# A two-layer encoder on one core: the last unit's down weights in four chunks, and expert rows gated by ScalarE and added by GpSimd

## What was changed

The two down pieces of the last unit are issued as four chunks each, chunk c of both experts before chunk c+1, each pair on a semaphore of its own (four semaphores of earlier use are taken over). The down product of the last unit goes chunk by chunk, with both halves of the columns in each, in place of half by half. For tiles 2 and 3 ScalarE multiplies each gathered row by its gate in place, GpSimd adds the two rows, and VectorE's `merge` is one addition. The order on VectorE becomes, in layer 0, merge 0, norm 0, merge 1, merge 2, norm 1, merge 3, norm 2, norm 3, and in layer 1 merge 0, merge 1, norm 0, merge 2, norm 1, merge 3, norm 2, norm 3.

```diff
--- before.py
+++ after.py
@@ -69,6 +69,7 @@
 
 
 IN_HALVES = (GATE, 0)
+IN_CHUNKS = [(DOWN, p) for p in range(NE) if first_unit(p) == LAST]
 
 
 def homes():
@@ -80,7 +81,8 @@
     for _, p, kind in sorted(later):
         free.sort()
         _, b, by, u = free.pop(0)
-        loads[b] += 2 if (by, u) == IN_HALVES else 1
+        if (kind, p) not in IN_CHUNKS:
+            loads[b] += 2 if (by, u) == IN_HALVES else 1
         home[kind, p] = (b, loads[b])
         refill.setdefault((by, u), []).append((kind, p))
         free.append((turn_in_program(kind, final_unit(p)), b, kind, final_unit(p)))
@@ -295,10 +297,14 @@
             return [sem(f"{name}_{i}") for i in range(n)]
 
 
-        sq_in, prm_in, tab_in, gatew_in = (sem(n) for n in ("sq_in", "prm_in", "tab_in", "gatew_in"))
+        sq_in, prm_in, gatew_in, xs_zeroed = (sem(f"{n}_or_chunk_of_last_down_weights_in") for n in (
+            "sq_in", "prm_in", "gatew_in", "xs_zeroed"))
+        tab_in = sem("tab_in")
+        last_down_in = [sq_in, prm_in, gatew_in, xs_zeroed]
+        before_chunks = [16, 16 * 11, 16 * 3, 16 * 4]
         wout_in, lnp_in = sem("wout_in"), sem("lnp_in")
         win_first = wv_in = sems("first_or_v_weights_in", 2)
-        zero_set, xs_zeroed = sem("zero_set"), sem("xs_zeroed")
+        zero_set = sem("zero_set")
         ring_in, masks_in = sems("ring_in", 2), sem("masks_in")
         half_gate = sem("first_gate_half_done")
         xg_in, buf_in = sems("xg_in", 2), [sems("weights_in0", BUFFERS), sems("weights_in1_or_x_or_win_in", BUFFERS)]
@@ -320,7 +326,8 @@
             "a_done", "tanh_done", "ratio", "ratio_sqrt", "scanned"))
         gelu_arg, gelu_sig, gelu_done = sem("gelu_arg"), sem("gelu_sig"), sem("gelu_done")
         lru_done, ret_var, ret_std, ret_done, retT_ps, retT_done = (sem(n) for n in (
-            "lru_done", "ret_var", "ret_std", "ret_done", "retT_in_psum", "retT_done"))
+            "lru_done", "ret_var_or_rows_gated", "ret_std_or_rows_paired", "ret_done", "retT_in_psum", "retT_done"))
+        rows_gated, rows_paired = ret_var, ret_std
         op_ps, op_used, op_added = sem("outproj"), sem("outproj_used"), sem("outproj_added")
         var_done, std_done, ln_done = sem("ln_var"), sem("ln_std"), sem("ln_done")
         ln_centred, ln_scaled = sem("ln_centred"), sem("ln_scaled")
@@ -463,7 +470,13 @@
                         if pieces:
                             sp.wait_ge(done[L], count)
                         for piece, p in pieces:
-                            load(L, piece, expert_at[p], HOME[piece, p][0])
+                            if (piece, p) not in IN_CHUNKS:
+                                load(L, piece, expert_at[p], HOME[piece, p][0])
+                        for c in range(NF):
+                            for piece, p in pieces:
+                                if (piece, p) in IN_CHUNKS:
+                                    sp.dma_start(weights(L, HOME[piece, p][0], piece)[:, c, :],
+                                                 expert(wdl, L, expert_at[p])[:, c, :]).then_inc(last_down_in[c], 16)
                 sp.wait_ge(table_done, 2 * L + 2)
                 rounds = sp.value_load(tbl[0:1, T_ROUNDS:T_ROUNDS + 1], min_val=0, max_val=ROUNDS)
                 with sp.Fori(0, ROUNDS, 1) as r:
@@ -813,6 +826,20 @@
                     for c in range(NF):
                         last = pe.transpose(ps[:, 6, c * P:(c + 1) * P], hid[:, c:FE:NF], ident)
                     last.then_inc(hidT_ps[L], 1)
+
+                def last_down():
+
+                    pe.wait_ge(hidT_done[L], LAST + 1)
+                    pe.wait_ge(y_copied[L], LAST * 2)
+                    for c in range(NF):
+                        pe.wait_ge(last_down_in[c], before_chunks[c] + 16 * len(IN_CHUNKS) * (L + 1))
+                        for half in range(2):
+                            for a, n, p in strips(LAST):
+                                last = pe.matmul(ps[a:a + n, 2 + half, :], hidT[:, c, a:a + n],
+                                                 home(DOWN, p)[:, c, half * 512:(half + 1) * 512],
+                                                 start=(c == 0), stop=(c == NF - 1))
+                            if c == NF - 1:
+                                last.then_inc(down_mm[L], 1)
 
                 def down(u):
                     arrived(DOWN, u)
@@ -873,7 +900,7 @@
                 rounds = pe.value_load(tbl[0:1, T_ROUNDS:T_ROUNDS + 1], min_val=0, max_val=ROUNDS)
                 copies = pe.value_load(tbl[0:1, T_COPIES:T_COPIES + 1], min_val=2 * NU, max_val=2 * (NU + MAXX))
                 turn_hidden(LAST)
-                down(LAST)
+                last_down()
                 pe.wait_ge(h_scaled, L + 1)
                 with pe.Fori(0, ROUNDS, 1) as r:
                     with pe.If(r < rounds):
@@ -1252,6 +1279,13 @@
                             sigmoid(j + NU)
                             store(j + NU, 0, (j + NU // 2) * 16)
 
+            def gate_rows(L, t):
+
+                act.wait_ge(gathered[t], (L + 1) * 32)
+                for k in range(2):
+                    row = Yg[L][t // 2][:, 2 * (t % 2) + k, :]
+                    nc.scalar.activation(row, row, ACT.Copy, scale=gts[:, t, k:k + 1]).then_inc(rows_gated, 1)
+
             norm_std(0, 0)
             norm_std(0, 1)
             turn_copies(1, 0)
@@ -1268,7 +1302,9 @@
                     act.wait_ge(v_ps, k + 1)
                     copy(v1[:, t, (k % 2) * 512:(k % 2 + 1) * 512], ps[:, k, :]).then_inc(v_done, 1)
 
+            gate_rows(0, 2)
             norm_std(1, 0)
+            gate_rows(0, 3)
             turn_copies(2, 0)
             norm_std(1, 1)
             norm_std(1, 2)
@@ -1376,8 +1412,11 @@
             turn_copies(3, 3, (1,))
             norm_std(2, 3)
             moe(1)
+            gate_rows(1, 2)
             for t in range(NT):
                 norm_std(3, t)
+                if t == 0:
+                    gate_rows(1, 3)
                 if t < NT - 1:
                     act.wait_ge(ln_centred, t + 1)
                     nc.scalar.activation(h[:, t, :], h[:, t, :], ACT.Copy, scale=col("rst1", t, 1)).then_inc(ln_scaled, 1)
@@ -1722,9 +1761,14 @@
 
                 def merge(t):
 
-                    dve.wait_ge(gathered[t], (L + 1) * 32)
                     if t == 0:
                         dve.wait_ge(h_scaled, L + 1)
+                    if t >= 2:
+                        dve.wait_ge(rows_paired, HR + 2 * L + t - 1)
+                        v.tensor_tensor(h[:, t, :], Yg[L][t // 2][:, 2 * (t % 2), :], h[:, t, :], ALU.add
+                                        ).then_inc(merged, 1)
+                        return
+                    dve.wait_ge(gathered[t], (L + 1) * 32)
                     done(v.scalar_tensor_tensor(h[:, t, :], Yg[L][t // 2][:, 2 * (t % 2), :], gts[:, t, 0:1], h[:, t, :],
                                                 ALU.mult, ALU.add))
                     v.scalar_tensor_tensor(h[:, t, :], Yg[L][t // 2][:, 2 * (t % 2) + 1, :], gts[:, t, 1:2], h[:, t, :],
@@ -1744,18 +1788,17 @@
                     elif t == NT - 1:
                         shift(t, ln_centred)
 
+                merge(0)
                 if L == 0:
-                    merge(0)
+                    norm(0)
+                    merge(1)
+                else:
                     merge(1)
                     norm(0)
-                    merge(2)
-                    merge(3)
-                else:
-                    for t in range(NT):
-                        merge(t)
-                    norm(0)
-                for t in range(1, NT):
-                    norm(t)
+                for t in range(2, NT):
+                    merge(t)
+                    norm(t - 1)
+                norm(NT - 1)
 
             def add_mixer(L):
                 if L == 0:
@@ -2158,6 +2201,11 @@
                         pool.indirect_dma_start(Yg[L][t // 2][:, 2 * (t % 2) + k, :], None, xs,
                                                 bass.IndirectOffsetOnAxis(ap=dst[:, t, k:k + 1], axis=0)
                                                 ).then_inc(gathered[t], 16)
+                for t in (2, 3):
+                    pool.wait_ge(rows_gated, HR + 2 * (2 * L + t - 1))
+                    rows = Yg[L][t // 2]
+                    pool.tensor_tensor(rows[:, 2 * (t % 2), :], rows[:, 2 * (t % 2), :], rows[:, 2 * (t % 2) + 1, :],
+                                       ALU.add).then_inc(rows_paired, 1)
 
             moe(0)
             pool.wait_ge(v_done, 2 * NT)
```

## The program it belongs to

```python
def _moe(h, router_w, w_gate, w_up, w_down):
    ...
    def expert_block(args):
        xblk, e = args
        hid = jax.nn.silu(xblk @ w_gate[e]) * (xblk @ w_up[e])
        return hid @ w_down[e]

    yb = lax.map(expert_block, (xb, block_e)).reshape(P, D)
    y = jnp.zeros((T, D), h.dtype).at[buf_tok].add(yb * buf_gate[:, None].astype(yb.dtype))
    return y.reshape(B, S, D)
...
        y = _moe(h, router_w, moe_w_gate[layer], moe_w_up[layer], moe_w_down[layer])
        h = _layer_norm(DN_ALPHA * h + y, ln_w[layer, 1], ln_b[layer, 1])
```

## Where the time went without the edit

| what | value |
|---|---|
| median of three executions (lowest, highest) | 1251.62 us (1248.41, 1252.68) |
| span of the profiled execution | 1246.1 us |
| TensorE matmul busy | 1201.1 us, 96% |
| VectorE busy | 548.5 us, 44% |
| ScalarE busy | 213.7 us, 17% |
| GpSimd busy | 173.2 us, 14% |
| mean DMA rate | 237 GB/s |
| DMA rate, 1180 to 1215 us | 424 GB/s |
| granted clock of TensorE, 1180-1215 / 1215-1224 / 1224-1246 us | 1.00 / 0.81 / 0.92 |
| last VectorE instruction | starts at 1241.55 us, takes 1.28 us |

### Profiler output for the unedited kernel

The page is one execution under the profiler, slowest core; times in us unless marked ns, Lnnn a source line. Parts: engine busy times, 40 slices in busy tenths (PEclk is TensorE's granted clock), DMA queues, the critical chain, the costliest instruction groups (busy, mean ns, idle before and its releaser), DMA issues.

```text
span 1246.1 us, 14131 instructions
## 1 busy us (share of the span) xinstructions
PE 1201.1 (96%) x5555; PEld 575.6 (46%) x5555; DVE 548.5 (44%) x1066; ACT 213.7 (17%) x336; POOL 173.2 (14%) x132
## 2 busy tenths in 40 slices
PE   8999999899999998899999999999899899999987
PEld 4784474443333333444555555555454433333332
DVE  1885881763111112700655575557625723111107
ACT  0018300210000001112122212221112100000002
POOL 0002100003000002000222232223300022000013
PEclk9999999999999999999999999999999899999998
DMA  9900096399999999343222012200055899999994
GB/s 343 362 1 0 30 393 248 141 346 402 425 428 427 426 427 391 131 117 135 68 68 68 15 54 68 67 0 1 0 218 221 325 400 414 427 427 427 428 423 170
DMA packets 78547, 294.74 MB, mean 237 GB/s; under 512 B 6580, under 2 KB 46360, under 8 KB 65688
## 3 DMA queue, kind: packets, MB, share of 16 engines
q1 hardware_dynamic: 67904, 266.22, 54.3%
q0 software_dynamic: 4896, 17.83, 3.6%
q10 hardware_dynamic: 5688, 9.85, 2.1%
HBM read 271.34 MB, written 22.54 MB: 236 GB/s over the span
## 4 chain that ended last, share of the span: by engine, by line
PE 84%; DVE 7%; DMA 6%; issue 1%; ACT 0%; SPq 0%; DVEq 0%
PE ps L788 20%; PE ps L969 15%; PE ps L825 9%; PE ps L694 8%; PE ps L577 4%; PE ps L991 4%; PE ps L574 4%; PE ps L956 4%; DMA W<-moe_w_down 3%; DMA S<-moe_w_down 3%; PE ps L1021 2%; PE ps L562 2%; PE ps L742 2%; PE ps L845 1%; PE ps L665 1%; DVE S L2042 1%
## 5 line engine op out<-in xcount | busy, mean ns | idle before, releaser
L788 PE MATMUL ps<-W,S 128*64 128x512 f32 (+1 forms) x1200 | 272.7, 593 | 2.0 <-DMA W<-moe_w_up 0.9
L969 PE MATMUL ps<-hT,W 128*128 128x512 f32 x512 | 232.5, 593 | 0.7 <-ACT W L1099 0.7
L788 PEld LDWEIGHTS ps<-W,S 128*64 128x64 f32 (+1 forms) x1200 | 81.6, 123 | 132.6 <-issue 130.7
L788 PE MATMUL ps<-S 128*32 128x512 f32 (+1 forms) x592 | 140.4, 593 | 0.0
L969 PEld LDWEIGHTS ps<-hT,W 128*128 128x128 f32 x512 | 92.8, 191 | 90.4 <-issue 88.5
L825 PE MATMUL ps<-W,hT 128*64 128x512 f32 (+1 forms) x512 | 114.6, 600 | 5.5 <-DMA W<-moe_w_down 2.3
L2180 POOL TENSOR_TENSOR W<-S,sq 128x256 f32<-128x256 f32 x64 | 73.5, 1148 | 159.3 <-PE ps L991 115.5
L1099 ACT ACTIVATE hT<-ps 128x512 f32<-128x512 f32 x68 | 39.1, 597 | 319.1 <-PE ps L825 235.4
L2138 POOL DMA_INDIRECT S<-token_rows,row_at x18 | 17.4, 968 | 505.3 <-PE ps L742 287.1
L825 PE MATMUL ps<-S,hT 128*32 128x512 f32 (+1 forms) x384 | 84.9, 594 | 1.0 <-DVE hT L1983 1.0
L2084 DVE TENSOR_TENSOR S<-S 128x512 f32<-128x512 f32 x64 | 47.8, 747 | 68.2 <-PE ps L991 56.3
(11 more groups left out here) (309 smaller groups left out, 1401.0 us busy)
## 6 DMA issues: line engine op xcount, KB each, us to landing
W<-moe_w_gate SPq DMA_DIRECT2D x22, 2048.0 KB, 17.1
W<-moe_w_up SPq DMA_DIRECT2D x20, 2048.0 KB, 17.1
W<-moe_w_down SPq DMA_DIRECT2D x20, 2048.0 KB, 22.0
S<-moe_w_down SPq DMA_DIRECT2D x12, 2048.0 KB, 22.3
S<-moe_w_up SPq DMA_DIRECT2D x10, 2048.0 KB, 18.9
S<-moe_w_gate SPq DMA_DIRECT2D x8, 2048.0 KB, 17.5
W<-w_in_odd SPq DMA_DIRECT2D x32, 512.0 KB, 6.5
slot_rows<-hT ACTq DMA_DIRECT2D x18, 512.0 KB, 10.7
```

The source lines that it names most:

```text
L788: last = pe.matmul(ps[a:a + n, bank, :], xgT[:, c, a:a + n], home(kind, p)[:, c, :], start=(c == 0), stop=(c == ND - 1))
L969: last = pe.matmul(ps[:, f % 2, :], ring[slot][:, f, c, :], hT[:, c, :], start=(c == 0), stop=(c == ND - 1))
```

## Forecast, written ahead of the run

TensorE's wait for the last down weights and VectorE's tile-by-tile merges and norms were taken to bound each layer's end. Layer 0's 1.4 + 1.2 = 2.6 us, less 0.1, gave 2.5 us: 1249.1 us, range 1245.5 to 1252.5.

## Measured

New time over old: 1.0025, so close to no change.

The changed kernel takes 1254.77 us in the median of 17 executions (1251.42 to 1258.37), the kernel before 1251.29 us in 17 beside it (1247.7 to 1255.25). The ratio is 1.0025, with a 95% interval of 1.0015 to 1.0036: slower by 1.9 to 4.5 us.

What follows compares the result with a forecast made beforehand.

Steps and rivals of the forecast that it cites:

- Chunks in layer 0: End of layer 0's experts: the last down product started about 1.4 us behind its hidden rows; some 1.4 us come back.
- Chunks in layer 1: End of layer 1's experts: the last down product starts at about 1214.3, not 1215.71, and ends 1.5 to 2.9 us sooner.
- that case: Layer 1's last down product still runs at TensorE's lower clock: the layer loses a microsecond.
- The new order in layer 0: Layer 0's end: merges of 2.5 and 1.2 us precede norm 1 in place of 4.95 us; norm 1 comes 1.2 us sooner.
- the 2.5 us for merge 1: Layer 0's end: the time assumed for merge 1 on VectorE, ahead of norm 1.
- The new order in layer 1: Layer 1's end: two 1.2 us merges between norms, VectorE ending about 1242.5 against 1242.83; the layer gives 0 to 0.4 us.
- TensorE's wait for tile 3: Layer 1's end: TensorE was to wait about 1 us for tile 3.
- that for tile 2: Layer 1's end: TensorE waits 1 to 2 us for tile 2, whose rows pass through ScalarE and a GpSimd addition.
- The strongest other way named in the prediction: Last sums: idle TensorE lowers its clock, late ScalarE and GpSimd delay tile 3; layer 1 loses 3 to 4 us, kernel 1253.

## Afterwards

### Why the prediction was wrong

The prediction was 1249.1 us, 0.2% faster, in a range of 1245.5 to 1252.5. The kernel takes 1254.77 us, 0.25% slower. The forecast's sum was 1.4 us gained by the chunks in layer 0, 1.2 us gained by the new order there, and 0.1 us lost in layer 1. The same terms in the profiles are 1.3 us gained, 1.2 us lost and 2.4 us lost. The second had the wrong sign and the third was sized far too small.

**The main cause.** At the end of layer 1 VectorE has hardly a pause between the norms, and the change puts two merges between them. From norm 0 to norm 3 it takes 13.89 us in place of 10.30, and these 3.6 us are more than the 1.2 us by which norm 0 now starts sooner. Of the 3.6 us, 1.2 are GpSimd's hold on merge 3, for without GpSimd's additions of the bias the stretch took 12.65 us; the other 2.4 are the two merges. With layer 1's end alone put back, the ratio to the old kernel falls from 1.0025 to 0.9985. The new ends alone, without the chunks, give 1.005, and the chunks alone 0.9973.

**Chunks in layer 0: right for the profiled executions.** It was said that the last down product starts about 1.4 us sooner, behind its hidden rows. From the hidden copy to the last copy of the product it is 8.01 us in place of 9.28, so 1.3 us. In four of the six kernels with chunks that stretch took 8.0 to 8.2 us. In the other two the product ran partly at TensorE's lower level and the stretch took 9.58 us, no less than before.

**Chunks in layer 1: mechanism right, size too large.** It was said that the down product ends 1.5 to 2.9 us sooner and norm 0 begins near 1225.0, 2.9 us sooner. Norm 0 begins 13.20 us behind the hidden copy in place of 14.42, so 1.2 us. The wait for the weights is gone, but the product still runs partly at TensorE's lower level, 1.2 GHz (granted clock 0.55 in its first 3.4 us), and takes 8.78 us. The prediction named that case and put a microsecond on it. Ahead of the product TensorE had been idle 0.84 us and 0.78 us around the turning of the hidden rows. In two of the six kernels with chunks it takes 7.4 us, at a granted clock of 1.00 and with a wait of some 0.3 us for the last chunk; in the other four it takes 8.8.

**The new order in layer 0: wrong in sign.** It was said that norm 1 comes 1.2 us sooner because only 3.7 us of merges would stand ahead of it in place of 4.95. Counted from the last copy of the down product, it came 1.2 us later (14.78 us in place of 13.60). Merge 1's first pass took 3.38 us in place of 1.28, and the first multiply of norm 0 1.73 in place of 1.27, both beside a row addition of GpSimd. With the old end of layer 0 put back, the pass took 1.28 us and tile 1 reached TensorE 1.17 us sooner. The step that failed is the 2.5 us for merge 1, the duration of two VectorE passes taken from a stretch in which GpSimd did nothing; here they took 4.66 us, as the first of them was held by GpSimd's row addition.

**The new order in layer 1: seen, but priced too low.** The prediction had two merges of 1.2 us between the norms and VectorE's last instruction ending at 1242.5 us against 1242.83, as norm 0 was to begin 2.9 us sooner. The step that failed is this sum of VectorE's end, in three terms: norm 0 began 1.2 us sooner and not 2.9; merge 3 took 2.45 us in place of 1.2; and the tile behind it came late to TensorE, which left 3.87 us between norm 2 and norm 3 in place of 3.43. TensorE's wait for tile 3 was to be about 1 us and was 1.92; that for tile 2 was to be 1 to 2 us and was 1.14. The sum there is 3.6 - 1.2 = 2.4 us lost, where 0 to 0.4 gained was forecast and 0.1 lost went into the sum. Without the bias addition on GpSimd merge 3 took 1.21 us and the stretch 12.65 us, 2.35 us over the 10.30 of before, which is about the two merges at their plain price.

**The two engines hold each other in full.** In layer 1, GpSimd's addition starts at 1238.20 and needs 2.35 us when nothing is beside it, so it ends at about 1240.5; merge 3 starts at 1239.21 and ends at 1241.66, 1.2 us behind that. It did not run at half speed, it waited and then ran at its plain speed. The Trainium skill, "SBUF — State Buffer", section "Who interferes with whom", has this as a rule: a VectorE instruction with two SBUF inputs contends with a GpSimd instruction that reads SBUF, what they share is an exclusive lock, and the order of issue decides which of the two blocks. The traces agree, with 3.38, 2.45 and 3.46 us for passes of 1.2 to 1.3. The recorded starts do not always show that order: with layer 1's merges by turns and all on VectorE, the pass of 3.46 us began 0.04 us ahead of GpSimd's addition and was still the one held. The traces agree with its other side too: the statistics read PSUM and took 1.29 us at 1235.96 beside GpSimd's row addition.

**The strongest other way named in the prediction** was 1253 us, by a late ScalarE and GpSimd pair and a lower clock. The time is near, the mechanism is not. The rows of tile 3 were added by 1238.25 and VectorE came to them only at 1239.21, so the pair was not late; VectorE was full, and held. Nor did the last sums run at a lower clock: the granted clock from 1227.8 to 1246 us is 1.00.

**What stays open.** The four stretches of the two profiles sum to +2.3 us of a measured 1.9 to 4.5. In the ratios, the new end of layer 1 costs 0.17% where layer 0 has its old one (0.999 against 0.9973 with both put back), and that of layer 0 costs 0.12% where layer 1 has its old one (0.9985 against 0.9973). Together these are 0.29%, 3.6 us, and the profiles have 2.5 and 1.2 us for them. But each costs more where the other is new: 0.40% for layer 1's (1.0025 against 0.9985) and 0.35% for layer 0's (1.0025 against 0.999). So the two new ends together cost 0.52% over the chunks alone, 2.9 us more than one by one. With the intervals of the four ratios added in squares this surplus is 0.23% with 0.23% to either side, at the edge of the noise. The two profiles have a place for it: from tile 1 on TensorE to layer 1's hidden copy it is 702.86 us in the changed kernel and 700.08 with the chunks alone, and the difference is the last up product, which waited 2.04 us in place of 0.60 and took 8.78 us in place of 7.09. Whether that belongs to the change or to one execution was not measured. The chunks alone save at least 2.0 us by the times, of which the profiles show 1.3. With whole weights the stretch from the hidden copy to the last copy took 9.3 and 10.7 us in layer 0, and 10.8 and 12.0 in layer 1, in the two profiles that have them, and this spread was not measured further.

### What to carry to other kernels

When merges are put between norms to let a waiting engine start sooner, add up the engine that runs both: here VectorE needed 3.3 us for a norm and TensorE 3.4 us for a tile, and the merges between them went onto the end. Before an operation with two SBUF operands is given to GpSimd to relieve VectorE, look which VectorE passes with two SBUF operands will run beside it, and price each of them at its own time plus what is left of GpSimd's. Weights that arrive last are worth loading in the order in which the product takes them: in this kernel, alone, that change was worth 0.27%.

### What was not expected of the hardware

An instruction of GpSimd for which neither VectorE nor TensorE waits can be the costly one. The additions of the bias run behind the norms, only stores wait for them, and they were off the path in the old order, but when the merges came between the norms they fell onto them: 2.45 us for a pass of 1.22, and, with merges in two passes, 3.46 and 3.45 us for passes of 1.28, so that norm 0 to norm 3 took 19.76 us where three norms of 3.25 us and four plain passes of 1.28 would make 14.9. GpSimd is held in the same way: its row addition in layer 0 took 3.22 us in place of 2.35, beside a VectorE pass that had begun 0.27 us before it.

TensorE's clock fell to its lower level behind short idle times, and not always. Behind idle times of 0.84 and 0.78 us in layer 1 the last down product took 8.8 us in four kernels with chunks, and behind the same idle times it ran at a granted clock of 1.00 in two. Behind waits of 2.30 and 2.20 us for whole weights it took 8.5 us (granted clock 0.83) and 9.8 us (0.72). The same 32 matmuls take 7.1 us at a granted clock of 1.00, and such a stretch of 1.5 us or so is half of what was to be measured.
